# Last sums of a mixture-of-experts layer: early ranks gated and added by themselves, other products reordered

### What is the reference?

```python
routed = sum over the 6 ranks k of  weight[token, k] * expert_out[token, k]
x = x + g2 * (routed + shared)
y = x * rsqrt(mean(x * x, -1) + 1e-6) * g_final
```

### What was edited?

Rank 0 of tile 0 goes from VectorE to TensorE. The early ranks' sum no longer waits for the PSUM sum: for tiles 0 to 2 GpSimd multiplies it by g2 and adds it to X, for tile 3 VectorE does the same. `routed` multiplies the PSUM sum by g2 and adds that to X. TensorE's products get another order, and the diagonals of tile 1 are formed one step earlier.

```diff
-ON_PE = [(2, 1), (2, 1, 0), (2, 1, 0), (3, 2, 1, 0)]
+ON_PE = [(2, 1, 0), (2, 1, 0), (2, 1, 0), (3, 2, 1, 0)]
...
+        pre_ready, pre_added = x1_part, x1_ready
+        PRE_BASE = NT
+        POOL_PRE = 3
...
+            pool.wait_ge(g2_ready, 1)
+            for t in range(POOL_PRE):
+                acc = y_row(t, 5)
+                pool.wait_ge(pre_ready, PRE_BASE + t + 1)
+                chain(pool.tensor_tensor(acc, acc, G2[0], ALU.mult))
+                pool.tensor_tensor(X[:, t, :], X[:, t, :], acc, ALU.add).then_inc(pre_added, 1)
...
-            for t in (2, 3):
-                pe.wait_ge(g2_ready, t - 1)
-                shared_out(t)
-            rank_out(3, 3)
-            for t in range(4):
-                rank_out(t, 2)
-            for t in range(4):
-                for k in ON_PE[t][-2:] if t else (1,):
-                    rank_out(t, k)
+            rank_out(0, 2)
+            pe.wait_ge(g2_ready, 1)
+            shared_out(2)
+            rank_out(0, 1)
+            rank_out(1, 2)
+            pe.wait_ge(g2_ready, 2)
+            shared_out(3)
+            rank_out(1, 1)
+            rank_out(3, 3)
+            rank_out(2, 2)
+            rank_out(3, 2)
+            rank_out(2, 1)
+            rank_out(0, 0)
+            rank_out(1, 0)
+            rank_out(2, 0)
+            rank_out(3, 1)
+            rank_out(3, 0)
...
             gate_rows(1)
+            diagonals(1)
             first_term(1)
-            for t in range(1, 4):
-                diagonals(t)
+            diagonals(2)
+            diagonals(3)
...
             def routed(t):
                 acc = y_row(t, 5)
-                if t == 0:
-                    dve.wait_ge(yb_ld[0], 16)
-                    add_rank(0, 0)
                 dve.wait_ge(sd_done, t + 1)
+                dve.wait_ge(g2_ready, 2)
+                if t < POOL_PRE:
+                    dve.wait_ge(pre_added, PRE_BASE + t + 1)
                 for n in range(2):
-                    a = acc[:, 512 * n:512 * n + 512]
-                    ins = dve.tensor_tensor(a, a, sd_out(t, n), ALU.add)
+                    c = slice(512 * n, 512 * n + 512)
+                    ins = dve.tensor_tensor(acc[:, c], sd_out(t, n), G2[0][:, c], ALU.mult)
                 ins.then_inc(acc_ready, 1)
                 dve.wait_ge(acc_ready, t + 1)
-                dve.wait_ge(g2_ready, 2)
-                chain(dve.tensor_tensor(acc, acc, G2[0], ALU.mult))
                 dve.tensor_tensor(X[:, t, :], X[:, t, :], acc, ALU.add).then_inc(fin_x, 1)
...
             for t in range(4):
                 ...
                     add_rank(t, k)
+                if t < POOL_PRE:
+                    dve.sem_inc(pre_ready)
+                else:
+                    acc = y_row(t, 5)
+                    dve.wait_ge(g2_ready, 1)
+                    chain(dve.tensor_tensor(acc, acc, G2[0], ALU.mult))
+                    chain(dve.tensor_tensor(X[:, t, :], X[:, t, :], acc, ALU.add))
```

More of the change, by code:

```diff
@@ L232, in build @@
         EJ = at(a_tmp + 4736, TOPK, NE)
-        DIAG = [at(o, n, P) for o, n in ((a_tmp + 4864, 2), (a_tmp + 2048, 3), (a_tmp + 2432, 3), (a_tmp + 2816, 3))]
+        DIAG = [at(o, n, P) for o, n in ((a_tmp + 4736, 3), (a_tmp + 2048, 3), (a_tmp + 2432, 3), (a_tmp + 2816, 3))]
         LATE = at(a_tmp + 4608, P)
```

### What does the profiler show before the change?

One profiled execution on the slowest core, in us unless ns is written; L12 is line 12 of the kernel. 1 busy time (PEld: TensorE's weight loads), 2 busy tenths in 40 slices (PEclk: granted clock), 3 DMA queues, 4 the chain that ended last, 5 costly groups with the idle time before them and its releaser, 6 DMA issues.

```text
span 1098.2 us, 19189 instructions
## 1 busy us (share of the span) xinstructions
PE 1043.5 (95%) x6411; PEld 610.4 (56%) x6412; DVE 399.5 (36%) x972; ACT 278.9 (25%) x733; POOL 295.4 (27%) x499
## 2 busy tenths in 40 slices
PE   4999999999998999999999989999999999999894
PEld 1677755555666445865555545555555555555541
DVE  3633310664765126842222221222222222222157
ACT  3200003665754004121112111211111111111132
POOL 1000002003441000333443433443434433434312
PEclk9999999999999999999999999999999999999997
DMA  8822245005770006769999999999999999999882
GB/s 339 295 77 77 77 172 184 4 1 189 288 257 1 0 1 232 276 237 391 360 327 404 415 416 413 414 415 415 411 399 376 398 413 413 415 412 413 340 325 92
DMA packets 80515, 304.29 MB, mean 277 GB/s; under 512 B 13478, under 2 KB 15592, under 8 KB 63064
## 3 DMA queue, kind: packets, MB, share of 16 engines
q1 hardware_dynamic: 63480, 268.26, 62.4%
q0 software_dynamic: 16336, 33.08, 8.0%
q10 hardware_dynamic: 656, 2.36, 0.5%
HBM read 290.52 MB, written 33.82 MB: 295 GB/s over the span
## 4 chain that ended last, share of the span: by engine, by line
PE 55%; DMA 8%; DVE 2%; ACT 1%; issue 1%; SPq 1%; POOL 0%; ACTq 0%; POOLq 0%; DVEq 0%
PE bank L1149 25%; PE bank L1156 12%; DMA arena<-in_w_down 8%; PE bank L1060 5%; PE bank L1142 4%; PE bank L746 1%; PE bank L747 1%; PE bank L1206 1%; PE bank L1237 1%; PE bank L1161 1%; PE bank L1066 1%; PE bank L1122 1%; SPq L404 0%; DVE arena L2021 0%; DVE arena L2041 0%
## 5 line engine op out<-in xcount | busy, mean ns | idle before, releaser
L1149 PE MATMUL bank<-arena 128*64 128x256 f32 x2880 | 335.1, 386 | 10.3 <-DMA arena<-in_w_down 10.3
L1149 PEld LDWEIGHTS bank<-arena 128*64 128x64 f32 x2880 | 203.9, 138 | 116.3 <-issue 26.8
L2010 DVE COPY arena<-bank 128x512 f32<-128x512 f32 x90 | 62.3, 692 | 347.1 <-PE bank L1149 347.1
L1156 PE MATMUL bank<-arena 128*64 128x512 f32 x728 | 171.9, 592 | 0.6 <-DVE arena L2003 0.6
L610 POOL DMA_INDIRECT arena<-h_rows,arena x94 | 99.3, 1056 | 80.9 <-POOL arena L607 79.0
L618 POOL DMA_INDIRECT y_rows<-arena x91 | 93.1, 1024 | 84.0 <-POOL arena L615 40.3
L795 PE MATMUL bank<-arena 128*128 128x288 f32 x448 | 108.9, 406 | 0.3 <-DVE arena L1653 0.3
L795 PEld LDWEIGHTS bank<-arena 128*128 128x128 f32 x448 | 85.0, 190 | 24.5 <-issue 1.1
L1515 ACT ACTIVATE arena<-bank 128x128 f32<-128x128 f32 x90 | 25.0, 278 | 269.5 <-PE bank L1149 269.5
L2003 DVE COPY arena<-bank 128x512 f32<-128x512 f32 x91 | 62.9, 691 | 78.2 <-PE bank L1156 78.2
L1156 PEld LDWEIGHTS bank<-arena 128*64 128x64 f32 x728 | 53.0, 137 | 65.0 <-issue 51.5
(11 more groups left out here) (297 smaller groups left out, 1075.5 us busy)
## 6 DMA issues: line engine op xcount, KB each, us to landing
arena<-in_w_gate SPq DMA_DIRECT2D x64, 1024.0 KB, 13.9
arena<-in_w_up SPq DMA_DIRECT2D x64, 1024.0 KB, 16.6
arena<-in_w_down SPq DMA_DIRECT2D x64, 1024.0 KB, 17.9
arena<-in_w_ada SPq DMA_DIRECT2D x8, 2048.0 KB, 11.0
arena<-in_w_in SPq DMA_DIRECT2D x5, 2048.0 KB, 7.9
arena<-in_w_ada SPq DMA_DIRECT2D x8, 1024.0 KB, 17.1
arena<-y_rows SPq DMA_DIRECT2D x4, 2048.0 KB, 17.7
arena<-in_w_out SPq DMA_DIRECT2D x2, 2048.0 KB, 9.6
```

The costliest lines, as they stand in the source:

```text
L1149: last = pe.matmul(bank[0][n * SLOT:n * SLOT + SLOT, 0:2 * P].rearrange("p (g f) -> p g f", f=P), HGT[:, k % 4, k // 4, :], w[:, :, n * P: ...
L1156: last = pe.matmul(bank[3][n * SLOT:n * SLOT + SLOT, :], AE[:, f, :], DN[j][:, f, 512 * n:512 * n + 512], start=(f == 0), stop=(f == 1))
L2010: dve.tensor_copy(hgt, bank[1][:, :]).then_inc(hgt_ready, 1)
```

### How fast was the old version?

| what | value |
| --- | --- |
| median of 3 runs | 1097.81 us (1095.07 to 1101.51) |
| the profiled execution: time, span | 1099.99 us, 1098.2 us |
| TensorE, VectorE, ScalarE, GpSimd busy over the span | 95%, 36%, 25%, 27% |
| mean granted TensorE clock | 0.986 |
| last expert product to end of span | about 1048 to 1098.2 us |

### What happened to the run time?

New time over old: 1.0079, so slower.

The changed kernel took 1105.98 us (median of 4 runs, 1105.27 to 1107.69) against 1096.44 us (4 runs) for the kernel before: ratio 1.0079, 95% interval 1.0058 to 1.0099. By the ratio it is slower by some 8.7 us; the two medians lie 9.5 us apart.

A forecast was written before the change was run, and what follows sets the result against it. VectorE was taken as the bound from tile 0's handover, which TensorE would make 10.7 us later; less 5.5 saved, plus 1.5 for the clock, 1097.8 + 6.7 = 1104.5 us, between 1099.5 and 1109.

The forecast's parts named there:

- TensorE would stand 5.6 us for rank 2: Ahead of TensorE's first product: rank 2's load, issued at 1045.6, lands at 1055.9; TensorE stands from 1050.30, 5.6 us.
- Rank 1 would be there when its product comes: Rank 1's last load, issued by 1055.2, is there at about 1061, when its first product on TensorE comes up.
- Tile 0 would be complete 22.7 us after the first product: Nine rank products plus 7.14 us of shared products on TensorE: tile 0 done at 1078.6, 10.7 us later than before.
- Later tiles would follow faster than VectorE takes them: Behind tile 0, TensorE completes tiles faster than VectorE takes them; no time was added for this.
- The half clock: After TensorE's standing still, the first products may run at half clock for a few us; 1.5 us on average.
- VectorE's tail would be 5.5 us shorter: VectorE's work from tile 0 on: about 5.0 us of gating and some 0.5 us of waiting saved.
- The operations saved: Gating leaves VectorE's tail: 1.22 us and a little issue for each of four tiles, about 5.0 us.
- waiting ahead of the first scaling: Some 0.5 us of waiting before the first scaling in VectorE's tail would be saved.
- GpSimd's six operations would not show: GpSimd's six operations have over 20 us in which to run and should add no time.
- The sum: Net 5.2 us from tile 0's delay less VectorE's saving, plus 1.5 us for the clock: 6.7 us slower.
- the landing: Rank 2's load lands 10.3 us after its issue at 1045.6, at 1055.9.
- The way to the other side: Rank 2 in time or wait hidden: tile 0 only 4.9 us later, about 1097 us; no chance of its own given.

### Why the kernel became slower, and how the prediction stood to it

The main cause is the new order of TensorE's products. Its first product needs the load of rank 2, and TensorE stood 6.80 us until that landed, in a stretch that the shared products, which need no load, had filled. With those products alone put first again, and all else as changed, the stretch from the products that prepare the gate g2 to the end of the span (the tail, 50.2 us before) fell from 58.8 to 53.5 us. The kernel took 1100.5 us instead of 1106.0, which is 1.0027 instead of 1.0079 of the kernel before, each counted in its own set of runs.

The 3.3 us by which that tail is still longer than before have two bounds side by side: the new order among the rank products, and VectorE slowed beside GpSimd. Taking back one alone does little: the tail is 53.5 us with the whole old order and GpSimd's part kept, and 52.8 with only the shared products first and GpSimd's part given back to VectorE. With the whole old order and GpSimd's part given back it is 48.3.

By the traces the 8.6 us are made up as follows. VectorE takes tile 0, that is, starts on its PSUM sum, 13.3 us later: 6.5 because the first product starts 8.8 us into the tail and not 2.3; 1.7 because the clock had fallen to half meanwhile; 5.1 because nine rank products (1.73 us each) and not six now run before tile 0 is complete, its own rank 0 among them. From tile 0 to the end it is 25.6 us in place of 30.4, so that 4.7 come back.

Point by point:

- *TensorE would stand 5.6 us for rank 2, whose load lands 10.3 us after its issue.* Right in kind, low in size: the first product started 6.5 us later than the first product before. In this execution the load landed 11.1 us after its issue.
- *Rank 1 would be there when its product comes.* Right: the trace of the changed kernel has no wait of TensorE for a load but the one for rank 2. With the shared products put first its product comes sooner, and there TensorE did wait 2.5 us for rank 1.
- *Tile 0 would be complete 22.7 us after the first product.* Right at the full clock: 22.65 us in a run in which seven extra products on TensorE filled the wait and kept the clock up, and 24.36 in the changed kernel.
- *Later tiles would follow faster than VectorE takes them.* Right: after tile 0 VectorE waited for no other prompt tile's PSUM sum.
- *The half clock would cost 1.5 us on average.* It cost 1.7.
- *VectorE's tail would be 5.5 us shorter.* It was 4.7. The operations saved came to what was forecast, but the 0.47 us of waiting ahead of the first scaling did not go: it became 0.74. Counted from the end of tile 0's residual add, VectorE reaches that point 1.25 us sooner, and GpSimd's root is there only 0.98 sooner.
- *GpSimd's six operations would not show.* True of this kernel's time only because TensorE was later still; as a reading it failed, and that the sum did not suffer from it is luck. It took GpSimd as free for VectorE. In fact VectorE's operations on two SBUF rows took about 3.3 us beside it instead of 1.2 or 1.3, and its early work ended 27.9 us into the tail; where VectorE did GpSimd's part itself, it ended at 22.6. With the old order of products that is the bound: 1099.8 us with GpSimd's part (1.0020 of before), 1096.6 without (0.9974).

The sum was 6.7 us and the traces show 8.6; the terms that were mis-sized are the landing (0.9 too little), VectorE's tail (0.8 too much) and the clock (0.2 too little). The forecast of 1104.5 us, slower, held against 1105.98. It lies nearer than its sum by luck: it was counted from 1097.8 us, and the kernel before took 1096.44 beside the changed one.

The way to the other side that the prediction named was rank 2 in time, tile 0 only 4.9 us later and about 1097 us (by its own figures 5.1: 10.7 less the 5.6 of standing). It did not happen in any of the three executions profiled with the new order: TensorE waited 6.80 and 7.82 us for rank 2, and 1.16 us behind seven extra products. The rest of the change does pay: with the old order of products, the early ranks gated apart by VectorE alone and rank 0 of tile 0 on TensorE, the kernel took 1096.6 us, 0.9974 of before (0.9963 to 0.9986). No run shows the gating apart from the move of rank 0.

Not settled: why the same load of rank 2 lands between 10.0 and 12.1 us after its issue from one execution to the next (eight profiles).

### What carries over to other kernels?

Order the work of an in-order engine by when each operand lands, and keep work that needs no load for the gap: the first item that waits holds up all behind it. When work is moved to an engine off the critical path, ask what it takes from the engine that it relieves; here the help cost VectorE more than it gave. And when a chain ends in an engine that takes the tiles in order, ask when its first tile is ready: here VectorE waited for the PSUM sum of tile 0 and of no prompt tile behind it.

### What did the runs show of the hardware?

GpSimd and VectorE hold each other up on elementwise work over SBUF. GpSimd's multiply of 128x1024 started at 1064.47 and took 2.35 us; VectorE's scalar_tensor_tensor started 0.09 us later and ended 1.08 us after it, 3.34 us instead of 1.28. GpSimd's add behind it then took 3.20 us, and VectorE's next operation, a multiply, 3.25 us. In the runs in which VectorE did GpSimd's part itself the same two kinds of operation took 1.28 and 1.22 us. VectorE's operations with one operand in PSUM took 0.68 us for 128x512 in every kernel, but they never ran beside GpSimd's large ones, so nothing is shown of them.
The Trainium skill, "SBUF — State Buffer", section "SBUF: two separate sides", calls the port pair that the two engines share "an exclusive lock, not a bandwidth split", held for the whole instruction by whoever starts first; a VectorE operation with two SBUF inputs is in it against a GpSimd operation that reads SBUF. The trace agrees: the VectorE operation that alone takes 1.28 us ended 1.08 us after GpSimd's multiply did, and the next, which alone takes 1.22 us, 1.09 us after GpSimd's add. The two engines took turns.
The Trainium skill, "GPSIMD Engine Reference", section "Elementwise — side-by-side cycle accounting", has 4497 ns for a tensor_tensor of 2048 float32 elements, from which half, 2.25 us, would be an estimate for 1024; the trace has 2.35 us for the multiply that started first.

In a stand of TensorE of 6.80 us the granted clock fell to half, and the first four pieces behind it took 3.66 us; with the stand filled by extra products the clock stayed at 1.00 and they took 1.95 us. In the run with the shared products first, a stand of 2.53 us left the clock at 1.00.
